# Bias strips written from all 128 partitions, and the input's transposes in two halves with the first projection tile between them

## The diff under test

The tables now lie on 128 partitions, 16 for each head: the group A table comes in eight loads, each of one head's row broadcast to 16 partitions, and the group B table is widened by a copy ahead of its small matmul. Each strip is so made 16 times, and each partition writes its strip 8 times to DRAM; the bytes in DRAM are the same. GpSimd no longer waits for the last slab (`NSLAB`) before it issues these writes, but for the first projection tile (`nat_mm`, 1); the place in its stream, behind the loads of the second norm's columns, is the same. On TensorE the transposes run in two halves (prompt tokens 0 to 511, then the rest), with projection tile 0 between them.

```diff
+    tab_wide, COPIES = CA + 7856, P // HEADS
...
             for i, name in enumerate(("g_mix_pre", "g_ffn_pre")):
                 pool.dma_start(T(R_G + 8 * i, KT), ins[name][0].rearrange("(t p) -> p t", p=P),
                                allow_slow_non_contiguous=True).then_inc(cols_in, 16)
-            pool.dma_start(T(tab_a, 2 * REL + 1, HEADS), ins["rel_bias_a"][0]).then_inc(tab_in, 16)
+            for h in range(HEADS):
+                pool.dma_start(T(tab_a, 2 * REL + 1, COPIES, COPIES * h), ins["rel_bias_a"][0, h].partition_broadcast(COPIES)).then_inc(tab_in, 16)
             pool.dma_start(T(tab_b, HEADS, BUCKETS), ins["t5_bias"]).then_inc(tab_in, 16)
             pool.dma_start(T(hot_b, STRIP_B, BUCKETS), ins["t5_onehot"]).then_inc(tab_in, 16)
             pool.wait_ge(var_done, 1)
...
                                    d_ada[c, D * (3 + j):D * (4 + j)].rearrange("(t p) -> p t", p=P),
                                    allow_slow_non_contiguous=True).then_inc(mod_in, 16)
             pool.wait_ge(strip_done, 3)
-            pool.wait_ge(slab_mm, NSLAB)
-            pool.dma_start(d_strip_a, view(T(STRIPS, 1, HEADS), [[0, P], [1, STRIP_A]])).then_inc(strip_out, 16)
-            pool.dma_start(d_strip_b, view(T(STRIPS + STRIP_A, 1, HEADS), [[0, P], [1, STRIP_B]])).then_inc(strip_out, 16)
+            pool.wait_ge(nat_mm, 1)
+            for dst, src, n in ((d_strip_a, strip_a, STRIP_A), (d_strip_b, strip_b, STRIP_B)):
+                pool.dma_start(dst.rearrange("h (r i) c -> (h r) i c", r=COPIES),
+                               view(T(src, 1), [[0, P // COPIES], [1, n]])).then_inc(strip_out, 16)
 
         @block.scalar
         def _(act):
...
 
             for i in range(KT):
                 if i == 2:
-                    pe.wait_ge(tab_in, 48)
-                    nc.tensor.matmul(B(7, STRIP_B, HEADS), T(tab_b, HEADS, BUCKETS), T(hot_b, STRIP_B, BUCKETS),
+                    pe.wait_ge(tab_done, 1)
+                    nc.tensor.matmul(B(7, STRIP_B), T(tab_wide, P, BUCKETS), T(hot_b, STRIP_B, BUCKETS),
                                      start=True, stop=True).then_inc(strip_mm, 1)
                 slab(i)
             pe.wait_ge(ident_done, 3)
...
                     mm = nc.tensor.transpose(B(0, 2, c0=2 * (4 * j + i)), T(twice + 512 * j + P * i, P, 2), ident[0:2, 0:2])
             mm.then_inc(col_mm, 1)
             pe.wait_ge(xn_done, NT)
-            turn_pe(nc, pe, turned, ht_act, ht_dve, lambda t, c: T(KA + D * t + c, P, rows_of(t)), T, B, ident)
-            pe.wait_ge(ht_act, HT_ACT)
-            pe.wait_ge(ht_dve, HT_DVE)
-            pe.wait_ge(wnat_in, 48)
-            pe.wait_ge(strip_done, 3)
-            pe.wait_ge(col_done, 2)
             wn = T3(CA, KT, NAT_W)
 
-            for t in range(NT):
+            def tile(t):
                 r = rows_of(t)
                 b0 = 0 if t % 2 else 6
                 if t >= 2:
...
                         mm = nc.tensor.matmul(B(bank, n, r), T(HT + NTOK * k + P * t, r), wn[:, k, lo:lo + n],
                                               start=(k == 0), stop=(k == KT - 1))
                 mm.then_inc(nat_mm, 1)
-                if t:
-                    slab(KT + 2 * t - 2)
-                    slab(KT + 2 * t - 1)
+
+            def first_tile(half):
+                if half == 1:
+                    pe.wait_ge(ht_act, KT // 2)
+                    pe.wait_ge(ht_dve, KT // 2)
+                    pe.wait_ge(wnat_in, 48)
+                    pe.wait_ge(strip_done, 3)
+                    tile(0)
+
+            turn_pe(nc, pe, turned, ht_act, ht_dve, lambda t, c: T(KA + D * t + c, P, rows_of(t)), T, B, ident,
+                    ready=first_tile)
+            pe.wait_ge(ht_act, HT_ACT)
+            pe.wait_ge(ht_dve, HT_DVE)
+            pe.wait_ge(col_done, 2)
+
+            for t in range(1, NT):
+                tile(t)
+                slab(KT + 2 * t - 2)
+                slab(KT + 2 * t - 1)
             pe.wait_ge(doubled, 2 * NT)
             pe.wait_ge(row_dve, 10)
             for j, (which, dst, t0, n) in enumerate(k_units):
...
         def _(dve):
             nc.vector.memset(T(R_SS, NT), 1.0).then_inc(ss_zero, 1)
 
-            dve.wait_ge(tab_in, 48)
-            tab = T(tab_a, 2 * REL + 1, HEADS)
-            nc.vector.tensor_scalar(T(strip_a, 511, HEADS), view(tab, [[0, 511]], 2 * REL), -1.0, None, ALU.mult).then_inc(strip_done, 1)
-            nc.vector.tensor_scalar(T(strip_a + 511, 257, HEADS), view(tab, [[-1, 257]], 2 * REL), -1.0, None, ALU.mult).then_inc(strip_done, 1)
+            dve.wait_ge(tab_in, 16 * (HEADS + 2))
+            nc.vector.tensor_copy(T(tab_wide, P, BUCKETS), view(T(tab_b, 1, BUCKETS), [[1, HEADS], [0, COPIES]])).then_inc(tab_done, 1)
+            tab = T(tab_a, 2 * REL + 1)
+            nc.vector.tensor_scalar(T(strip_a, 511), view(tab, [[0, 511]], 2 * REL), -1.0, None, ALU.mult).then_inc(strip_done, 1)
+            nc.vector.tensor_scalar(T(strip_a + 511, 257), view(tab, [[-1, 257]], 2 * REL), -1.0, None, ALU.mult).then_inc(strip_done, 1)
             dve.wait_ge(strip_mm, 1)
-            nc.vector.tensor_scalar(T(strip_b, STRIP_B, HEADS), B(7, STRIP_B, HEADS), -1.0, None, ALU.mult).then_inc(strip_done, 1)
+            nc.vector.tensor_scalar(T(strip_b, STRIP_B), B(7, STRIP_B), -1.0, None, ALU.mult).then_inc(strip_done, 1)
             dve.wait_ge(ss_done, NT)
             nc.vector.tensor_scalar(T(R_RSTD, NT), T(R_SS, NT), 1.0 / D, EPS, ALU.mult, ALU.add).then_inc(var_done, 1)
             dve.wait_ge(rstd_done, 1)```

The helper that does the transposes has the hook already, and is not changed:

```python
def turn_pe(nc, pe, turned, ht_act, ht_dve, x_at, T, B, ident, ready=None):
    for j in range(17):
        if j >= 4:
            pe.wait_ge(ht_dve if j % 2 else ht_act, (j - 4) // 2 + 1)
        if ready and j % KT == 0:
            ready(j // KT)
        ...
```

More of the change, by code:

```diff
@@ L266, in front @@
         "ss_zero", "ss_done", "var_done", "rstd_done", "xn_done"))
-    ident_done, strip_mm, strip_done = (sem(n) for n in (
-        "ident_done", "strip_mm", "strip_done"))
+    ident_done, tab_done, strip_mm, strip_done = (sem(n) for n in (
+        "ident_done", "tab_done", "strip_mm", "strip_done"))
     turned, ht_act, ht_dve = sem("turned"), sem("ht_act"), sem("ht_dve")
```

## The program it belongs to

```python
def modulate(x, g, shift, scale):
    return rmsnorm(x, g) * (1.0 + scale[:, None, :]) + shift[:, None, :]

# adaLN: shift, scale and gate from the conditioning vector
jnp.split(jax.nn.silu(c) @ w_ada + b_ada, 6, axis=-1)

# projection of the modulated input
qa, ka, va, qb, kb, vb, qi, ki, wi = jnp.split(h @ w_in, offs, axis=-1)

# group A: bias of a pair of positions, from a table (8 heads, 257 distances)
bias = jnp.moveaxis(rel_table[:, jnp.clip(rel, -REL_CLIP, REL_CLIP) + REL_CLIP], 0, 1)
# group B: bias of a pair of positions, from a table (32 buckets, 8 heads)
bias = t5_table[t5_bucket(sel_pos - q_pos[None, :, None])]
```

## The kernel as it stood

| what | value |
|---|---|
| median of three runs | 1954.4 us |
| the profiled execution's own time | 1946.45 us |
| its span in the profile | 1944.7 us |
| TensorE busy (matmul) | 1718.3 us, 88% of the span |
| VectorE, ScalarE, GpSimd busy | 42%, 34%, 9% |
| mean granted clock of TensorE | 0.938 of full speed |
| DMA traffic over the span | 146.58 MB, mean 75 GB/s |
| first stage's last TensorE instruction ends | 182.4 us |
| second stage's first matmul starts | 280.5 us |

### One profiled run, no edit

How to read it: one execution, slowest core, us unless ns; L and a number is a source line. 1 busy time by engine, 2 the same in 40 slices (tenths; PEclk the granted TensorE clock), 3 DMA queues, 4 the chain that set the end, 5 groups by cost and what they waited for, 6 DMA issues and landing times. The chain is left out here.

```text
span 1944.7 us, 23643 instructions
## 1 busy us (share of the span) xinstructions
PE 1718.3 (88%) x9145; PEld 1376.3 (71%) x9145; DVE 819.8 (42%) x1600; ACT 658.6 (34%) x1215; POOL 169.6 (9%) x292
## 2 busy tenths in 40 slices
PE   4996029999978998899999749999999999999997
PEld 1543029998436875566665349999999999787876
DVE  2111016665889997556443141111111111446454
ACT  2100014554669994333332151111111111343333
POOL 2010000000421101112110100000000000102020
PEclk9998559999989997889999969999999999999999
DMA  9444961112200003000000041111111111543442
GB/s 350 173 159 53 64 153 50 44 44 74 69 1 1 2 1 133 22 22 23 33 28 8 24 157 44 43 43 54 43 43 44 53 43 43 211 150 124 152 141 97
DMA packets 97474, 146.58 MB, mean 75 GB/s; under 512 B 13648, under 2 KB 72088, under 8 KB 95312
## 3 DMA queue, kind: packets, MB, share of 16 engines
q1 hardware_dynamic: 93408, 135.18, 20.8%
q0 software_dynamic: 3984, 10.31, 4.6%
HBM read 128.48 MB, written 18.95 MB: 76 GB/s over the span
## 5 line engine op out<-in xcount | busy, mean ns | idle before, releaser
L1404 PE MATMUL ps<-h_hi,w_hi 128*128 128x352 f32 x1056 | 341.6, 323 | 8.1 <-DVE w_lo L1444 8.1
L1404 PE MATMUL ps<-h_lo,w_hi 128*128 128x352 f32 x1056 | 339.2, 321 | 0.0
L1404 PE MATMUL ps<-h_hi,w_lo 128*128 128x352 f32 x1056 | 338.9, 321 | 0.0
L636 PE MATMUL ps<-ht_hi,wb_hi 128*128 128x352 f32 x384 | 128.2, 334 | 98.3 <-DVE ht_lo L673 98.3
L950 PE MATMUL ps<-arena 128*128 128x512 f32 (+5 forms) x464 | 182.9, 511 | 30.7 <-DVE small L1142 15.9
L1404 PEld LDWEIGHTS ps<-h_hi,w_hi 128*128 128x128 f32 x1056 | 198.8, 188 | 8.2 <-DVE w_lo L1444 8.2
L1404 PEld LDWEIGHTS ps<-h_lo,w_hi 128*128 128x128 f32 x1056 | 199.1, 189 | 0.0
L1404 PEld LDWEIGHTS ps<-h_hi,w_lo 128*128 128x128 f32 x1056 | 198.5, 188 | 0.0
L937 PE MATMUL ps<-arena 128*128 128x64 f32 (+2 forms) x1280 | 166.1, 268 | 8.0 <-DVE arena L1008 3.2
L937 PEld LDWEIGHTS ps<-arena 128*128 128x128 f32 (+2 forms) x1280 | 155.0, 186 | 12.3 <-DVE arena L1008 3.6
L1444 DVE TENSOR_TENSOR w_lo<-raw_weights,w_hi 128x1024 fp32r<-128x1024 f32 x44 | 53.7, 1223 | 233.6 <-ACT w_hi L1418 233.6
(11 more groups left out here) (192 smaller groups left out, 2487.2 us busy)
## 6 DMA issues: line engine op xcount, KB each, us to landing
raw_weights<-in_w_down SPq DMA_DIRECT2D x66, 512.0 KB, 3.3
arena<-in_w_ada SPq DMA_DIRECT2D x24, 1024.0 KB, 9.8
raw_weights<-in_w_gate SPq DMA_DIRECT2D x22, 512.0 KB, 3.7
raw_weights<-in_w_up SPq DMA_DIRECT2D x22, 512.0 KB, 3.7
arena<-in_w_in SPq DMA_DIRECT2D x16, 512.0 KB, 3.7
arena<-in_x_prompt SPq DMA_DIRECT2D x4, 1024.0 KB, 17.7
arena<-in_w_out SPq DMA_DIRECT2D x2, 2048.0 KB, 10.4
arena<-in_x_prompt SPq DMA_DIRECT2D x8, 512.0 KB, 3.5
```

The source lines that it names most:

```text
L636: mm = nc.tensor.matmul(B(3 * i + c, CH), w_cut[s % 2][a][:, P * i:P * i + P], h_cut[s % 2][b][:, CH * c:CH * c + CH], start=(k == 0 and n ...
L1404: mm = nc.tensor.matmul(B(3 * i + c, CH), cut[i][a][:, P * k:P * k + P], h[:, NTOK * k + CH * c:NTOK * k + CH * (c + 1)], start=(k == 0 an ...
```

## On the chip

New time over old: 0.9526, so faster.

The kernel takes 1861.09 us after the change (median of 4 runs, 1859.92 to 1862.87) against 1953.75 us before it (4 runs, 1951.17 to 1956.75). The ratio is 0.9526, with a 95% interval of 0.951 to 0.9543: 92.7 us less, or 89 to 96 us by the interval.

What follows compares the result with a forecast made beforehand. The prediction took the end of the first stage as the bound: that stage ending 80 us earlier, less 1 to 4 us for the reordered start, gave about 77 us net, so 1877 us, range 1862 to 1900 us.

Steps and rivals of the forecast that it cites:

- What limits the strips: End of first stage: 8 source partitions limit the 4.5 MB of strips, about 85 us; otherwise their writes do.
- The idle stretch that was to take them: From about 146 us GpSimd waits 29.0 us, DMA engines 0.06 busy; strips issued there land before stores at about 177 us.
- One reading of the gap: Between first-stage transposes and the second stage's first matmul, TensorE stands still 98.1 us and no engine computes.
- what is left of the gap: End of first stage: only SyncE's issuing of gates and stores remains; stage ends near 197 us instead of 277.
- the three stores: SyncE's stores at the first stage's end, estimated at 2.4 to 4.4 us each to issue, from loads taking 4.84 us.
- The reordered transposes: First-stage start: TensorE waits once more between halves, perhaps also for projection weights; 1 to 4 us taken off.
- the writes into DRAM limit the strips: Rival at the first stage's end: strips still take some 85 us from 146 on, only 29 us saved; no separate chance.
- late tables hold up the slabs: Rival in first stage: broadcast loads land late, TensorE holds up slab ring over 35 us, strips slow; 1962 us; slower 0.02.

## Afterwards

### Why the prediction was right or wrong

**The main cause.** The first stage ended late because the 4.5 MB of bias strips, read from 8 neighbouring partitions, went out at 52 to 55 GB/s, and the block could not end before them and the stores queued behind them. Read from all 128 partitions they run at 383 GB/s and land 14.2 us after their issue instead of 96.0. TensorE's wait ahead of the second stage fell from 98.1 to 10.4 us, and the whole fell from 1953.75 to 1861.09 us. With 128 partitions and the reordered transposes, but released by the last slab as before, the kernel took 1874.37 us; with the early release alone (8 partitions) it took 1925.42 us, against 1952.63 us for the kernel before in the same set of runs. The width is the cause of most of it.

**What limits the strips.** The prediction said the 8 source partitions, if not the writes into DRAM. It is the source, and more exactly where those partitions lie. Eight partitions 16 apart, with the same copies, gave 106 GB/s where eight neighbours gave 53. The Trainium skill, page "SBUF — State Buffer", section "Door 1: the DMA port swizzle", states that a DMA's bandwidth goes by how many of 16 ports its partitions reach, at about 27.2 GB/s each. By its table, partitions 0 to 7 reach two ports and 0, 16, 32 to 112 reach four, which as an estimate from that page gives 54 and 109 GB/s; the traces agree, with 53 and 106. The step from 106 to 383 GB/s was not taken apart: the form with 128 partitions also changes how the copies are cut and shared out.

**The idle stretch that was to take them.** Right. The prediction put the strips into the stretch from 146 us on, in which the DMA engines were 0.06 busy. They were issued at 149.95 us and had landed by 165 us, ahead of the first store at 182.44 us. How much that place is worth depends on the width: 27 us from 8 partitions, where it only starts a slow transfer earlier, and 11 to 13 us from 128, where it keeps the strips out of the stores' way. One reading of the gap was too broad: the prediction said that no engine computes in it. That holds from 200 to 240 us; from 272 to 280 us ScalarE is busy for 2.2 us and VectorE for 1.2 us, which does not touch the sum.

**The step that failed: what is left of the gap.** The prediction gave SyncE's issuing of the gates and stores about 20 us (three stores at 2.4 to 4.4 us each, the rest about 10 us), and so put the stage's end near 197 us. Measured, SyncE begins 4.0 us later than before (181.13 against 177.10 us) and is through at 191.89 us: 10.8 us, the three stores 2.28 us together and the rest 8.5 us. So the mis-sized term is the three stores, put at 7 to 13 us. Their price was taken from two loads of the cache that took 4.84 us. Those come behind two copies of 960 KB and a load of 1 MB, and after the change, in the same place, they take 4.87 us again; the three stores come when the loads ahead of them (three of 512 KB, 5.0 us to landing) have nearly landed, and cost 0.41 to 1.30 us each. That the price of an issue hangs on what is in flight is shown by other rows:

```profile
172.39 1.47 SPq L560 DMA_DIRECT2D arena<-in_w_in  x3
...
287.57 2.05 SPq L597 DMA_DIRECT2D arena<-in_cache_b_k  x2
...
172.16 17.98 SPq L560 DMA_DIRECT2D arena<-in_w_in  x3
```

The first and the last are the same three loads of weights, in the kernel before, where the strips are not yet out, and with only the early release added, where the strips from 8 partitions are in flight. The middle one is a second pair of those cache loads in the kernel before, 9 us behind the first. So the second stage's first matmul comes 85.2 us earlier (195.27 against 280.51 us) where 77 us were forecast.

**The reordered transposes.** The prediction took 1 to 4 us off for them, for one or two more waits of TensorE. The size fits, the reason only in part. With all transposes first the last slab ended at 174.8 us instead of 178.1, so 3.3 us come with the new order. The wait that it adds is 1.06 us. Projection tile 1 takes 13.2 us where the kernel with all transposes first needed 11.4 us for each of its first two tiles: the granted clock in that stretch was 0.87, and 1.00 before the change. The first half of the transposes ran from 44 to 50 us at a granted clock of 0.50, and at 1.00 with all transposes first. That fall began before the two kernels differ in what TensorE does, so how much of the 3.3 us is the order's own stays open. The timed runs were too wide to show it in the whole (1857.7 us against 1861.09, with overlapping runs). The early release does not need the reorder: GpSimd comes to the strips behind other loads at about 146 us, long after the first tile.

**The 7.5 us between the traces and the timed runs.** The second stage starts 85.2 us earlier and the later stages take 1.6 us longer, so the two traces differ by 83.6 us, while the medians differ by 92.7. The profiled execution of the kernel before took 1946.45 us, 7.3 us under its median, and that of the kernel after 1.8 us over its own; together that is the difference. Eleven timed executions of the kernel before lie between 1946.12 and 1956.75 us. Which part of the kernel varies was not looked at, and stays open. The forecast was a gain of 77 us, with a range of 1862 to 1900 us, and the time fell 0.9 us under that range. Of the 15.7 us between the forecast and the medians, 8.2 are the earlier start of the second stage: the issuing was over-priced by 9.2 us, and the last slab came 4.0 us later where 3 had been taken off. The other 7.5 are this difference between traces and medians (9.1, less the 1.6 us by which the later stages are longer), for which the prediction took nothing. Either part alone would have left the time inside the range.

**The rivals.** That the writes into DRAM limit the strips, with 29 us saved, fell: the same bytes go to the same place at 383 GB/s. That late tables hold up the slabs, 1962 us, fell too: the third slab's matmuls started at 19.71 us instead of 17.34, and tile 0 of the projection was not late.

### What to carry to other kernels

When a DMA moves far less than its neighbours do at a high DMA busy share, look at which partitions it reads or writes: a small table that is written out many times should first be copied across the partitions. Price an instruction's issue from a row in which as much is in flight as will be after the change: here the same three loads took 1.47 us to issue, or 17.98 us beside the slow strips. And when a block ends with a wait for a transfer, both the rate of the transfer and the place of its issue count, but the place alone gave back no more here than the time by which it was earlier (27 of 29 us).

### What the runs showed of the hardware that was not expected

The DMA engines' busy share seems to count time in which they only wait. In the kernel before, from 200 to 240 us they moved 55 GB/s at a share of 0.96, and from 244 to 268 us, when the first strip had landed, nearly the same at half the share (the last three numbers are TensorE's clock, the DMA share and GB/s):

```profile
244.00:268.00 24.00, 0.00 (x0) 0.00 (x0) 0.00 (x0) 0.00 (x0) 0.00 (x0) 0.50 0.50 52
```

So the share says little of how much more could be moved: twice the share brought no more. A slow transfer also holds up the others: with the strips in flight from 8 neighbouring partitions, a store of 256 KB from all partitions took 60.2 us to land, and 5.1 us after the change.
